# The retention's mix from rounded high and low parts, and the heads' norm and gate linear in one block

**Profiler page.** The page is one execution under the profiler, slowest core; times in us unless marked ns, Lnnn a source line. Parts: engine busy times, 40 slices in busy tenths (PEclk is TensorE's granted clock), DMA queues, the critical chain, the costliest instruction groups (busy, mean ns, idle before and its releaser), DMA issues. The chain is left out here.

```text
span 3128.3 us, 38374 instructions
## 1 busy us (share of the span) xinstructions
PE 2891.9 (92%) x15496; PEld 2340.3 (75%) x15496; DVE 1301.4 (42%) x1946; ACT 996.5 (32%) x1488; POOL 996.3 (32%) x478
## 2 busy tenths in 40 slices
PE   6889886789999998899997989999899999999998
PEld 3767775668888887889645767888678877886686
DVE  7866655551182135531134226411364554203523
ACT  3235554233211211422104323222334333325432
POOL 1221221122232222644102433444353444242342
PEclk9989998799999999999999999999999999999999
DMA  6400100321152123332331225432220111121121
GB/s 240 145 28 14 47 28 1 119 83 54 68 169 90 56 80 129 135 114 94 131 111 54 86 78 213 152 104 83 80 78 31 41 41 41 54 101 54 48 88 68
DMA packets 48530, 268.59 MB, mean 86 GB/s; under 512 B 5632, under 2 KB 6912, under 8 KB 27648
## 3 DMA queue, kind: packets, MB, share of 16 engines
q1 hardware_dynamic: 48384, 266.55, 24.4%
HBM read 264.43 MB, written 2.10 MB: 85 GB/s over the span
## 5 line engine op out<-in xcount | busy, mean ns | idle before, releaser
L420 POOL TENSOR_TENSOR shared_w_lo<-stage,shared_w_hi 128x2048 fp32r<-128x2048 f32 (+1 forms) x127 | 556.5, 4383 | 1245.1 <-ACT shared_w_hi L391 1245.1
L582 POOL TENSOR_TENSOR shared_w_lo<-stage,shared_w_hi 128x512 fp32r<-128x512 f32 (+2 forms) x233 | 297.2, 1306 | 611.6 <-ACT shared_w_hi L574 611.6
L391 ACT CAST shared_w_hi<-stage 128x2048 fp32r<-128x2048 f32 (+1 forms) x127 | 224.3, 1767 | 282.6 <-PE f_acc L484 183.2
L906 DVE TENSOR_TENSOR ffn_hidden<-f_acc,ffn_gate 128x512 f32<-128x512 f32 x66 | 37.7, 600 | 397.1 <-PE f_acc L484 389.1
L484 PE MATMUL f_acc<-norm_b_hi,shared_w_hi 128*128 128x512 f32 (+1 forms) x672 | 173.9, 340 | 0.0
L484 PE MATMUL f_acc<-norm_b_lo,shared_w_hi 128*128 128x512 f32 (+1 forms) x672 | 173.9, 340 | 0.0
L484 PE MATMUL f_acc<-ffn_hi,shared_w_hi 128*128 128x512 f32 (+1 forms) x528 | 159.7, 357 | 0.7 <-DVE ffn_lo L910 0.7
L484 PE MATMUL f_acc<-ffn_lo,shared_w_hi 128*128 128x512 f32 (+1 forms) x528 | 159.5, 356 | 0.0
L649 PE MATMUL two_acc<-norm_f_hi,shared_w_hi 128*128 128x512 f32 (+1 forms) x312 | 130.7, 419 | 9.6 <-DVE norm_f_lo L778 9.0
L896 ACT CAST ffn_hi<-ffn_hidden 128x768 f32 (+3 forms) x44 | 32.0, 728 | 332.7 <-DVE ffn_hidden L906 332.7
L574 ACT CAST shared_w_hi<-stage 128x1024 fp32r<-128x1024 f32 (+2 forms) x117 | 114.7, 1022 | 53.4 <-PE last_acc L649 42.9
(11 more groups left out here) (597 smaller groups left out, 6684.8 us busy)
## 6 DMA issues: line engine op xcount, KB each, us to landing
stage<-in_w_f0i SPq DMA_DIRECT2D x22, 1024.0 KB, 4.8
stage<-in_w_f1i SPq DMA_DIRECT2D x22, 1024.0 KB, 4.9
stage<-in_w_rv SPq DMA_DIRECT2D x16, 1024.0 KB, 4.9
mod_slots_a<-in_w_mod SPq DMA_DIRECT2D x24, 512.0 KB, 6.0
stage<-in_w_rqk SPq DMA_DIRECT2D x12, 1024.0 KB, 4.9
mod_slots_f<-in_w_mod SPq DMA_DIRECT2D x24, 512.0 KB, 3.6
mod_slots_e<-in_w_mod SPq DMA_DIRECT2D x24, 512.0 KB, 5.6
stage<-in_w_dqkv SPq DMA_DIRECT2D x12, 1024.0 KB, 4.9
```

The costliest lines, as they stand in the source:

```text
L391: nc.scalar.copy(w_hi[:, slot, 0:size], stage[:, slot, 0:size]).then_inc(hi_ready, 1)
L420: nc.gpsimd.tensor_tensor(w_lo[:, slot, 0:size], stage[:, slot, 0:size], w_hi[:, slot, 0:size].bitcast(F32), ALU.subtract)\
L582: last = nc.gpsimd.tensor_tensor(w_lo[:, index % 2, part], stage[:, index % 2, part], w_hi[:, index % 2, part].bitcast(F32), ALU.subtract)
L906: last = nc.vector.tensor_tensor(hidden[:, s:s + m], res[1][:, b, 0:m], gate[:, s:s + m], ALU.mult)
```

**Timings so far.**

- time, median of 3 (lowest to highest): 3138.35 us (3132.81 to 3142.49)
- the profiled execution's own time: 3130.34 us
- its span: 3128.3 us, granted clock 0.959 of full speed
- TensorE busy: 2891.9 us (92%)
- VectorE, ScalarE, GpSimd busy: 1301.4, 996.5, 996.3 us
- retention: first matmul of the scores starts: 1520.63 us
- last group of matmuls of the mix ends: 1644.55 + 3.60 us
- first and last matmul of `rg` start: 1670.8 and 1771.0 us

**Task.**

```python
def gated_head_norm(o, g_raw, gain=None):
    y = rms_norm(from_heads(o), gain) * jax.nn.silu(g_raw.reshape(b, l, h, dv).astype(F32))

def odd_mixer(h_ctx, h_lat, w_in, w_out, cos, sin, need_ctx):
    ...
    q_l = apply_rope(to_heads(p['q'], RET_HEADS).astype(F32), cos, sin)
    k_l = apply_rope(to_heads(p['k'], RET_HEADS).astype(F32), cos, sin) * k_scale
    v_l = to_heads(p['v'], RET_HEADS).astype(F32)
    o_fw, _ = retention_chunked(q_l, k_l, v_l, log_g_fw, s_fw)
    o_bw, _ = retention_chunked(flip(q_l), flip(k_l), flip(v_l), log_g_bw, s_bw)
    y_lat = gated_head_norm(o_fw + flip(o_bw), p['g']).astype(dt) @ w_out
```

**Change tried.** The mix takes values and decayed scores as high part and rest, three fp32r products in place of one fp32 matmul. ScalarE rounds both operands of each job, GpSimd takes both rests. The norm's squares are added on GpSimd, one sum matmul a head is left, and the norm of heads 0 to 2 is spread over the jobs of later heads. `rg` runs in the same block: its first weight tile is split during head 3, its weight buffers lie where the values of heads 0 to 2 were, its accumulator is that of the scores, and head 3's norm runs in its second tile. The values are stored by head. The modulation's product is written over its input.

```diff
-        v_tok = sb(ret_keys, "ret_v", [P, TOK // P, 2048])
+        v_at = room.take(v_size)
+        v_tok = nc.alloc_sbuf_tensor_at("ret_v", [P, RET_H, KB, 512], F32, offset=v_at)
...
+            def sum_head(pe, h):
+                pe.wait_ge(rs["added"], 3 * h + 3)
+                nc.tensor.matmul(p_sum[:], ones[:], rstd[:, h % 2, :], start=True, stop=True).then_inc(rs["summed"], 1)
...
+            def apply_gates(dve, t, j, count, res):
+                h, half = t % RET_H, t // RET_H
+                for u in range(2):
+                    dve.wait_ge(rs["gate"], 2 * t + u + 1)
+                    dve.wait_ge(rs["scaled"], 4 * h + 2 * half + u + 1)
+                    nc.vector.tensor_tensor(ret_out(h, 2 * half + u), ret_out(h, 2 * half + u), gate[:, u, :], ALU.mult)\
+                        .then_inc(unit_free, 1)
...
+            def last_scaled(dve, t):
+                if t == 1:
+                    for half in range(2):
+                        invert_head(dve, RET_H - 1, half)
+                    for e in range(4):
+                        scale_head(dve, RET_H - 1, e)
...
+            gates = linear("rg", n1_hi, n1_lo, feature_units(ONLY_LAT), gate_units, apply_gates, ahead=True,
+                           side=dict(sp=lambda sp, t: None, act=last_root, pe=last_sum, dve=lambda dve, t: None,
+                                     dve_after=last_scaled),
+                           joined=(scope, p_scores[:].rearrange("p a (o n) -> p a o n", o=1)))
...
                 @block.tensor
-                        pe.wait_ge(rs["decayed"], n + 1)
-                        if b == 0 and h >= 1:
-                            pe.wait_ge(rs["mixed_read"], h)
-                        for e in range(4):
-                            mm = nc.tensor.matmul(p_mixed[:, e, :], v_tok[:, b, h * 512 + e * P:h * 512 + (e + 1) * P],
-                                                  decayed[:, n % 3, :], start=b == 0, stop=b == KB - 1)
-                        mm.then_inc(rs["mixed"], 1)
+                        pe.wait_ge(rs["v_hi"], n + 1)
+                        pe.wait_ge(rs["d_hi"], n + 1)
+                        for x, (v, scored) in enumerate(((v_hi, d_hi), (v_lo, d_hi), (v_hi, d_lo))):
+                            if x == 1:
+                                pe.wait_ge(rs["v_lo"], n + 1)
+                            if x == 2:
+                                pe.wait_ge(rs["d_lo"], n + 1)
+                            for e in range(4):
+                                if x == 0 and b == 0 and h >= 1:
+                                    pe.wait_ge(rs["mixed_read"], 4 * (h - 1) + e + 1)
+                                mm = nc.tensor.matmul(p_mixed[:, e, :], v[:, n % 2, e * P:(e + 1) * P], scored[:, n % 2, :],
+                                                      start=b == 0 and x == 0, stop=b == KB - 1 and x == 2)
...
+                        if h >= 1 and b == 4:
+                            sum_head(pe, h - 1)
+                    gates["pe"](pe)
...
                 @block.vector
                         if n >= 1:
                             layer_1["sum_up"](dve, n - 1)
+                        if h >= 1 and b == 5:
+                            invert_head(dve, h - 1, 0)
+                        if h >= 2 and b == 0:
+                            invert_head(dve, h - 2, 1)
+                        if h >= 2 and b in (1, 2):
+                            for e in range(2 * b - 2, 2 * b):
+                                scale_head(dve, h - 2, e)
...
                 @block.scalar
+                    for n in range(JOBS_R):
+                        h, b = divmod(n, KB)
+                        decayed_hi(n)
+                        if h >= 1 and b == 0:
+                            copy_out(h - 1)
+                        if n + 1 < JOBS_R:
+                            values_hi(n + 1)
+                        if h >= 1 and b in (1, 2):
+                            square_out(h - 1, 2 * b - 2)
+                            square_out(h - 1, 2 * b - 1)
+                        if h == RET_H - 1 and b == 3:
+                            first_gate_hi(act)
+                        if h >= 1 and b == 5:
+                            root_head(act, h - 1)
...
+                @block.gpsimd
...
+                    values_lo(0)
+                    for n in range(JOBS_R):
+                        h, b = divmod(n, KB)
+                        decayed_lo(n)
+                        if n + 1 < JOBS_R:
+                            values_lo(n + 1)
...
-        gate_linear("rg", n1_hi, n1_lo, qk_ret, ACT.Silu, ahead=True, source=ret_norm)
```

More of the change, by code:

```diff
@@ L1069, in sum_up @@
                         bias, out = cols("ada_b")[:, m:m + 1], ada[:, m:m + 1]
-                    nc.vector.tensor_tensor_reduce(product, buffer[:, n % slots, :], conds[:, v, :], 1.0, bias,
+                    to = buffer[:, n % slots, :] if product is None else product
+                    nc.vector.tensor_tensor_reduce(to, buffer[:, n % slots, :], conds[:, v, :], 1.0, bias,
                                                    ALU.mult, ALU.add, out).then_inc(mod_summed, 1)
@@ L1183, in rest_of_layer_1 @@
         def rest_of_layer_1(scope):
-            return modulation([(1, m, (0,)) for m in range(24, 48)], sb(scope, "conds_d", [P, 2, D])[:],
-                              sb(scope, "mod_slots_f", [P, 2, D]), sb(scope, "mod_product_f", [P, D])[:])
+            return modulation([(1, m, (0,)) for m in range(24, 48)], sb(scope, "conds_d", [P, 1, D])[:],
+                              sb(scope, "mod_slots_f", [P, 2, D]), None)
         def block_2(scope):
@@ L1582, in _ @@
                     more.rest()
-        aw = {k: sem("attend_" + k) for k in ("lat_scores", "scores", "scores_read", "maximum", "exp", "reciprocal", "scaled",
+        aw = {k: nc.alloc_semaphore(name="attend_" + k) for k in ("lat_scores", "scores", "scores_read", "maximum", "exp", "reciprocal", "scaled",
                                              "turned", "turned_read", "mixed", "out_read")}
@@ L1765, in program @@
         attn.close()
[L1768 to L1855, removed]
@@ L2313, in program @@
             linear("ckv0", c_hi, c_lo, feature_units([(0, CTX)]), copy_units(k_ctx1, 0), source=norm_c, ahead=True)
-            linear("ckv1", c_hi, c_lo, token_units(2), copy_token_units(v_tok, 2, LAT // P),
+            linear("ckv1", c_hi, c_lo, token_units(2), copy_values(v_tok, 2, LAT // P),
                    side=dict(sp=lambda sp, t: None, act=norm_d_act, pe=norm_d_pe, dve=norm_d_dve))
@@ L2342, in program @@
                              loads=[(rope[:], "retrope", rope_loaded)], joined=joined_r)
-            values = linear("rv", n1_hi, n1_lo, token_units(4), copy_token_units(v_tok, 4, in_order=True), joined=joined_r)
+            values = linear("rv", n1_hi, n1_lo, token_units(4), copy_values(v_tok, 4, in_order=True), joined=joined_r)
             with stage_block() as block:
@@ L2370, in program, with ret_place @@
         weights.close()
-        KB = TOK // P
         def ret_out(h, j):
             return qk_ret[:, 2 * h + j if j < 2 else 8 + 2 * h + j - 2, :]
-        rs = {k: sem("ret_" + k) for k in ("table_0", "table_1", "scores", "decayed", "mixed", "mixed_read")}
+        def ret_place(name, shape, at, dtype=F32):
+            return nc.alloc_sbuf_tensor_at(name, shape, dtype, offset=v_at + at)
+        ring.buffers = [ret_place(f"ret_w_{part}", [P, 2, SLOT], n * 2 * SLOT * 4, F32R) for n, part in enumerate(("hi", "lo"))]
@@ L2378, in program @@
+        gate = ret_place("rg_gate", [P, 2, LAT], 4 * SLOT * 4)
+        assert 4 * SLOT * 4 + 2 * LAT * 4 <= 3 * KB * 512 * 4
+        rs = {k: sem("ret_" + k) for k in ("table_0", "table_1", "scores", "decayed", "mixed", "head_mixed", "mixed_read",
+                                           "squares", "added", "summed", "root", "rstd", "scaled", "gate", "d_hi", "d_lo", "v_hi", "v_lo")}
         with ExitStack() as scope:
             table = sb(scope, "ret_decay", [P, 2, 12 * P])
-            decayed = sb(scope, "ret_decayed", [P, 3, LAT])
+            decayed = [sb(scope, f"ret_decayed_{x}", [P, LAT]) for x in range(2)]
+            d_hi, d_lo, v_hi, v_lo = (sb(scope, f"ret_{n}", [P, 2, LAT], F32R) for n in ("d_hi", "d_lo", "v_hi", "v_lo"))
@@ L2381, in program, with wait_mixed @@
             layer_1 = rest_of_layer_1(scope)
+            squares = sb(scope, "ret_squares", [P, 2, LAT])
+            rstd = sb(scope, "ret_rstd", [P, 2, LAT])
             p_scores = psum(scope, "ret_p_scores", [P, 2, 512])
             p_mixed = psum(scope, "ret_p_mixed", [P, 4, 512])
+            p_sum = psum(scope, "ret_p_sum", [P, 512])
+            def wait_mixed(eng, n):
+                h, b = divmod(n, KB)
+                if b == KB - 1:
+                    eng.wait_ge(rs["head_mixed"], 4 * h + 4)
+                else:
+                    eng.wait_ge(rs["mixed"], (KB - 1) * h + b + 1)
@@ new lines, in scale_head, with gate_units @@
```

(122 more changed lines are left out.)

72 lines of the change are left out of this document (33 added, 39 removed).

**Predicted.** TensorE was taken to bound the retention; 250.8 us from 1520.6 to 1771.4 us would become 118 + 92 = 210 us, a gain of 40 us, a little less to be safe: 3101 us, range 3086 to 3120 us.

**Outcome.** The edit saved 1.5% of the run time.

| | before | changed |
|---|---|---|
| median of the runs | 3135.58 us (3130.55 to 3142.49, 4 runs) | 3088.1 us (3082.62 to 3091.3, 4 runs) |
| ratio to before, 95% interval | | 0.9847 (0.9823 to 0.9871) |
| the profiled execution's own time, and its span | 3130.34, 3128.3 us | 3085.75, 3083.9 us |
| TensorE busy | 2891.9 us | 2858.8 us |
| GpSimd busy | 996.3 us | 1094.9 us |

The kernel is 1.5% faster. Timed again, together with the first four experiments, the changed kernel took 3095.36 us (3077.61 to 3110.83, 4 runs) against 3137.06 us for the one before, ratio 0.9883 (0.9826 to 0.9941). So times carry the whole change well, and differences of 5 to 10 us between variants badly; for those the stages of the traces are used.

What follows compares the result with a forecast made beforehand.

Steps and rivals of the forecast that it cites:

- three gains: In retention and gate linear: cheaper mix about 16 us, norm's 22.6 us nearly gone, gate linear from 100.6 to 92 us.
- The mix, about 16 us less: Retention's mix: twelve fp32r matmuls take 2.74 us a job instead of 3.42, about 16 us less over 24 jobs.
- The norm's 22.6 us between the mix and the gate linear nearly vanish: Between the retention's mix and `rg`: the 22.6 us without a linear's product nearly vanish.
- The gate linear, from 100.6 to 92 us: In `rg`: 92 us instead of 100.6, with only head 3's norm left beside it.
- The loss of 9 us because VectorE and GpSimd hold the jobs up: Retention jobs: VectorE nearly full, so jobs in which it does a norm hold TensorE up, about 9 us.
- Nothing later hides the gain: After `rg`: the gain of 40 us stays, as TensorE bounds the following linears too.
- The rival, jobs of 7 us: Retention: product, rounding, rest outgrow a job; 7 us each, block 168 us, kernel about 3148 us; slower given 0.03.

Runs made afterwards that it cites:

- the first four experiments: Follow-up variants of the changed kernel or the one before, timed together with the changed kernel's repeat; ratios to before from 0.9839 to 0.9964.

**Why the prediction was right.**

The main cause of the measured gain is the merging of the norm and the gate linear into the retention's block, not the cheaper mix. With the merging alone and the mix left in fp32, the stretch from the first scores to the first matmul of the output linear fell from 254.3 to 220.6 us, 33.7 us, and the kernel took 0.9872 of the time before; with the rounded mix alone it fell by 10.1 us, and the kernel took 0.9964; with both by 38.6 us. The forecast was a gain of 40 us there and 3101 us in all, with 3086 to 3120 us as the range; 3088.1 us was measured, and 3095.36 us when it was timed again. Its three gains were right; the loss set against them was too small and had the wrong cause.

- **The mix, about 16 us less: right for the matmuls.** Four fp32 matmuls took 3.42 us a job and twelve fp32r ones 2.74; jobs were forecast at 4.45 us and took 4.48. The stage did not keep all of it, as said below.
- **The norm's 22.6 us between the mix and the gate linear nearly vanish: right.** The gate linear's first matmul follows the last mix at once. Two parts can be told apart. TensorE has twelve sum matmuls of 0.855 us fewer, 10.3 us; putting nine of them back cost 6.1 us. The other part is waiting, now covered: with the norm of only one head of four put ahead of the gate linear, and the same matmuls, TensorE stood 8.45 and 9.49 us, and the stage from the scores to the gate linear grew by 18.9 us.
- **The gate linear, from 100.6 to 92 us: right.** From its first matmul to its last it has 90.4 us between starts (100.2 before). Before, VectorE was still at norms when the first gates came, no accumulator came free, and TensorE was busy 2.16 of 12 us at a granted clock of 0.67. Now it misses 2.2 us of a window of 19.5 and the clock stays at 1.00. With the rounded mix alone this stage kept its 104.1 us up to the output linear, with the merging alone it took 93.2, so this part belongs to the merging.
- **The loss of 9 us because VectorE and GpSimd hold the jobs up: mis-sized, and put in the wrong place.** The stage from the first scores to the gate linear took 121.4 us, 12 us over the 109.4 us of TensorE's work. Of these, 4.6 us are a later start of the first mix than before and 2.5 us the slower first job behind it, at a lower granted clock. With one edit, the SiLU of the conditioning vectors moved behind the second rounding of scores, 4.0 of the 4.6 us and all of the 2.5 us went (121.4 to 114.8 us). ScalarE had nothing urgent before, so its wait for the vectors' transfer, 7.20 us there, cost nothing; now the roundings stood behind such a wait, 5.99 us, and made ScalarE the critical engine of the first job. What the forecast had in mind, VectorE and GpSimd holding the jobs up, cost about 3 us: five jobs of heads 2 and 3 are 0.2 to 0.9 us longer than the plain pace of 4.49 us (and the sum matmul, where they have one), 1.7 us in all, and the last job is 1.5 us longer than with nine of GpSimd's additions replaced by nine sum matmuls. The modulation sums took VectorE 1.64 us each, not the 2.65 us that was feared. The last 2 us or so are short waits at the start that the kernel before had too: the 109.4 us were matmuls alone, while the 127.6 us that they were held against were a measured stretch with 122.9 us of matmuls in it. That 9 us came near to 12 is luck, since their main cause, the late first mix, was not in the forecast.
- **The two gains are not additive.** 33.7 and 10.1 us are 43.8, and together they bring 38.6. In the merged block the rounding is worth 4.9 us by the traces; by time, 3096.29 us without it and 3095.36 with it, it does not show. Of the 16.4 us of matmul time that it saves, the late first mix took 4.5 there (4.9 us after the scores with the fp32 mix, 9.5 us with rounding), the slower first job 2.5, the gate linear 1.1 (93.2 against 94.3 us up to the output linear) and the waits inside later jobs the 3.2 us above, none of which the merged block with the fp32 mix has in its trace. Without the merging the same sum gives 16.4 less 6.7 less 2.3, or 7.4 us, and 10.1 us were measured. About 2.0 us of the difference are a wait for the copies of a finished head: at three heads' ends the distance between two mixes was 5.83 us before instead of 5.15, and with the rounded mix, which also copies each head out step by step, it stays at 4.49 there.
- **Nothing later hides the gain: right.** The output linear and the stage behind it, up to the feed-forward's first matmul, took 102.5 us in both traces.
- **The rival, jobs of 7 us because product, rounding and rest no longer fit: did not happen.** GpSimd's two rests of a job took 1.56 and 1.70 us instead of 1.3, and still fit into 4.48 us.

The forecast in total is 13 us above the measured median, and 5.6 us above the median when the kernel was timed again. It took a gain of 37 us, "a little less to be safe" than its own 40, where the stretch gave 38.6, and 5.8 us more lay in stages that the change does not touch. Of these, 3.6 us are in one stretch of the second block, and they go with the granted clock: it took 457.9 to 458.0 us in four traces at a clock of 0.97 and 460.8 to 461.6 us in the other four at 0.96, whichever parts of the change the kernel had. Ahead of the retention the first scores start between 1510.5 and 1522.1 us in kernels with the same work ahead of them; the cause of that is open. The remaining 6 us lie between traces and medians: the medians are 47.5 us apart and the traced spans 44.4, and the median before was 3138.35 us when the forecast was made and 3135.58 with one more run. The 13 us are thus mostly scatter, and not a gain that the forecast missed.

**What to carry to other kernels.**

When matmuls are the bound, look first for stretches with none of the big ones. A normalization between two linears runs through a chain over four engines. Here all four heads' norm, in the open, kept the next linear back for 22.6 us, one head's alone left TensorE idle for 17.9 us, and beside the next linear it cost that linear 1.1 us. Merging won 33.7 us, a cheaper form of the matmul alone 10.1. And when a change gives an engine its first urgent work, read what already stands in that engine's queue: a wait that was free, here 6 us for a transfer, moves onto the path.

**What the runs showed of the hardware.**

VectorE was slowed by GpSimd only in some instructions. The changed kernel's costliest groups between 1530 and 1640 us (busy us, mean ns, idle before and its releaser):

```profile
L2540 POOL TENSOR_TENSOR ret_d_lo<-ret_decayed,ret_d_hi 128x512 fp32r<-128x512 f32 x24 | 40.7, 1695 | 11.9 <-ACT ret_d_hi L2493 11.9
L1071 DVE CUSTOM_DVE_ANT_0 mod_slots_f<-mod_slots_f,conds_d,small 128x1024 f32<-128x1024 f32 x23 | 37.7, 1640 | 0.0
L2535 POOL TENSOR_TENSOR ret_v_lo<-ret_v,ret_v_hi 128x512 fp32r<-128x512 f32 x24 | 37.4, 1560 | 32.0 <-ACT ret_v_hi L2487 32.0
...
L2462 DVE TENSOR_TENSOR ret_decayed<-ret_p_scores,ret_decay 128x512 f32<-128x512 f32 x22 | 15.0, 680 | 32.4 <-PE ret_p_scores L2421 29.8 <-issue 2.6
L2338 DVE TENSOR_TENSOR ret_qk<-ret_qk,ret_rstd 128x512 f32<-128x512 f32 x8 | 13.9, 1770 | 0.0
```

The modulation sums, 1276 ns with GpSimd idle, took 1640 ns here, and the scalings 1770 ns, where four of them beside an idle GpSimd had 687 ns before; both read two operands from SBUF. That the sums now write over their input is not the reason: with the same writing and the mix left in fp32, GpSimd nearly idle, they took 1375 ns. The product with the decay table, which reads one operand from PSUM, took 680 ns against 691 before. At the start of `rg` two gate products stretch over 9.49 us beside two of GpSimd's rests:

```profile
1649.18 10.03 POOL L420 TENSOR_TENSOR ret_w_lo<-stage,ret_w_hi 128x2048 fp32r<-128x2048 f32 x2
...
1650.26 9.49 DVE L2351 TENSOR_TENSOR ret_qk<-ret_qk,rg_gate 128x512 f32<-128x512 f32 x2 [0.50 <-ACT rg_gate L2344]
```

The Trainium skill, "SBUF — State Buffer", section "SBUF: two separate sides", says that VectorE, when it reads two SBUF operands, and GpSimd take a shared pair of ports as an exclusive lock, and that the later one waits for the other's whole instruction. These traces agree: the two gate products end 0.5 us behind the two rests, the second at 1659.75 us where the rest ends at 1659.21, and the operation with a PSUM operand is not slowed.

The other finding is what a wait costs TensorE after it is over. When head 3's norm was put ahead of the gate linear, TensorE stood idle for 9.49 us, and behind that the 128x512 matmul started every 0.43 us for 5 us at a granted clock of 0.50, then every 0.23 at 1.00. In the changed kernel a late first mix was followed by 25 us at a mean granted clock of 0.90, TensorE having stood 5.79 us, and with that wait shortened to 1.78 us the clock stayed at 1.00. The price of one and the same wait is not fixed: behind 5.79 us of it the first job took 6.71 us at a granted clock of 0.59 in the changed kernel, and 5.47 us at 0.74 in the one with head 3's norm first, where that stretch is the same code. The Trainium skill, "TensorE: Matmul & The Clock Gate", section "Part 1: The HAM clock gate (the "warmup" mystery)", states that the slow level is the default and that activity releases it; the paces above, at 1.2 and 2.4 GHz, agree.
